# Six of twelve weight-chunk subtractions moved from VectorE to GpSimd

**Profiler page.** One profiled execution on the slowest core, in us unless ns is written; L12 is line 12 of the kernel. 1 busy time (PEld: TensorE's weight loads), 2 busy tenths in 40 slices (PEclk: granted clock), 3 DMA queues, 4 the chain that ended last, 5 costly groups with the idle time before them and its releaser, 6 DMA issues.

```text
span 409.1 us, 5521 instructions; the slowest of 8 cores (404.9 to 409.1 us)
## 1 busy us (share of the span) xinstructions
PE 398.2 (97%) x2075; PEld 338.9 (83%) x2075; DVE 281.0 (69%) x468; ACT 195.6 (48%) x296; POOL 58.4 (14%) x93
## 2 busy tenths in 40 slices
PE   9999999999999999999999999999999899999994
PEld 9999989888677888888888888888888788798783
DVE  3848999999899679736323163257458989989342
ACT  4737966846564343265044251212224876864120
POOL 0002303771020000300022020100000121323000
PEclk9999999999999999999999999999999999999998
DMA  8999865755967595100295412020120532666011
GB/s 233 318 343 316 274 219 199 207 164 168 282 209 218 195 285 203 54 2 0 50 346 170 130 51 89 15 67 10 53 77 26 163 122 70 214 179 225 10 53 52
DMA packets 23987, 61.98 MB, mean 152 GB/s; under 512 B 3084, under 2 KB 8472, under 8 KB 23832
## 3 DMA queue, kind: packets, MB, share of 16 engines
q1 hardware_dynamic: 22808, 60.32, 46.5%
q10 hardware_dynamic: 1152, 1.30, 1.3%
HBM read 55.31 MB, written 4.20 MB: 145 GB/s over the span
## 4 chain that ended last, share of the span: by engine, by line
PE 79%; DVE 8%; issue 4%; ACT 3%; DMA 3%; POOL 1%; SPq 0%; DVEq 0%; POOLq 0%; ACTq 0%
PE banks L1742 50%; PE banks L1854 16%; PE banks L1961 4%; PE banks L1771 3%; PE banks L1824 3%; DVE conv_out L1258 2%; PE banks L1981 2%; DVE scores L1354 2%; PE banks L1755 2%; DMA w_raw<-w_early 2%; DMA conv_back<-conv_spill 2%; DVE w_lo L1173 1%; ACT scores L1017 1%; ACT w_hi L782 1%; DVE probs L1384 1%
## 5 line engine op out<-in xcount | busy, mean ns | idle before, releaser
L1742 PE MATMUL banks<-kv_hi,x_parts 128*128 128x512 f32 x320 | 98.6, 389 | 0.0
L1742 PEld LDWEIGHTS banks<-kv_hi,x_parts 128*128 128x128 f32 x320 | 59.9, 188 | 12.3
L1742 PE MATMUL banks<-kv_lo,x_parts 128*128 128x512 f32 x160 | 62.3, 389 | 0.0
L1854 PE MATMUL banks<-x_parts,kv_hi 128*128 128x512 f32 x192 | 59.5, 391 | 0.0
L1173 DVE TENSOR_TENSOR w_lo<-w_raw,w_hi 128x1024 fp32r<-128x1024 f32 x36 | 43.2, 1220 | 9.0 <-ACT w_hi L782 6.7
L1258 DVE SCALAR_TENSOR_TENSOR conv_out<-conv_in,small_all,conv_out 128x256 f32<-128x256 f32 x120 | 49.0, 477 | 0.0
L782 ACT CAST w_hi<-w_raw 128x1024 fp32r<-128x1024 f32 x32 | 32.8, 1051 | 21.9 <-DMA w_raw<-w_early 21.7
L1854 PEld LDWEIGHTS banks<-x_parts,kv_hi 128*128 128x128 f32 x192 | 35.7, 188 | 7.5
L1854 PE MATMUL banks<-x_parts,kv_lo 128*128 128x512 f32 x96 | 37.4, 389 | 0.0
L1742 PEld LDWEIGHTS banks<-kv_lo,x_parts 128*128 128x128 f32 x160 | 30.0, 188 | 6.2
L1742 PE MATMUL banks<-w_hi,own_hi 128*128 128x512 f32 x80 | 32.0, 400 | 1.3 <-DVE w_lo L1173 1.3
(11 more groups left out here) (182 smaller groups left out, 759.5 us busy)
## 6 DMA issues: line engine op xcount, KB each, us to landing
w_raw<-w_early SPq DMA_DIRECT2D x32, 512.0 KB, 6.2
x_raw<-x_cols SPq DMA_DIRECT2D x16, 512.0 KB, 4.5
late_raw<-w_late SPq DMA_DIRECT2D x12, 512.0 KB, 5.2
kv_raw<-w_early SPq DMA_DIRECT2D x8, 512.0 KB, 13.5
rows_early<-x_rows SPq DMA_DIRECT2D x8, 512.0 KB, 4.4
rows_late<-x_rows SPq DMA_DIRECT2D x8, 512.0 KB, 6.3
w_raw<-w_early SPq DMA_DIRECT2D x8, 256.0 KB, 7.3
b_raw<-w_early SPq DMA_DIRECT2D x4, 512.0 KB, 13.7
```

The lines of the kernel that those rows point to most:

```text
L1742: done = nc.tensor.matmul(out, a, w, start=first and part == 0, stop=last and part == 2)
L1854: done = nc.tensor.matmul(out.rearrange("p (a b n) -> p a b n", a=2, b=2), w[:, k, cols], x, start=k == 0 and part == 0, stop=k == KD - 1 ...
```

**Old kernel.**

| what | value |
|---|---|
| time before, median of 3 runs | 409.4 us (409.25 to 410.0) |
| profiled execution, slowest core | 409.1 us span (cores 404.9 to 409.1) |
| PE busy | 398.2 us (97%) |
| DVE (VectorE) busy | 281.0 us (69%), 468 instructions |
| ACT (ScalarE) busy | 195.6 us (48%) |
| POOL (GpSimd) busy | 58.4 us (14%), 93 instructions |
| late_lo subtraction on DVE, median of 12 | 1218 ns |
| late_hi cast on ACT, median of 12 | 1047 ns |

**Computes.**

```python
h = rmsnorm(x, norm_pre_g)
u_c, z_c, q, k, v, z_a, g = split_cols(h @ w_in)
y_c = conv_branch(u_c, z_c, ...)                 # GLU, causal conv of width 31, layernorm, swish, projection
o = diff_attention(q, k, v, lam, lambda_init, subln_g)
    # per block of 128 queries and head: p = softmax(map 0) - lam * softmax(map 1); p @ v; rmsnorm per head
y_a = (o * silu(z_a)) @ w_attn_proj
gates = sigmoid(g)
mixed = gates[0] * y_c + gates[1] * y_a
out = mixed @ w_out
x = x + rmsnorm(out, norm_post_g)
```

**Change tried.** Chunks 4 to 9 are subtracted by GpSimd, with a semaphore of its own, in GpSimd's list of reciprocal norms: chunk 4 behind that of step 1, chunk 5 behind that of step 2, chunks 6 and 7 behind that of step 5, chunks 8 and 9 behind that of step 6. Chunks 0 to 3, 10 and 11 stay with VectorE at their places. TensorE waits for the semaphore of the engine that makes the chunk. Formula, data and buffers are the same.

```diff
@@ -229,6 +229,8 @@
 LATE_BY_STEP = {4: 1, 5: 2}
 LATE_IN_STEP = {2: (1,), 3: (2, 3), 4: (4,), 5: (5,), 7: (6, 7), 8: (8, 9), 9: (10, 11)}
 DISTANCE_STEPS = 4 * SEQ // BANK
+
+POOL_LATE = (4, 5, 6, 7, 8, 9)
 
 
 
@@ -451,7 +453,7 @@
     coef_step, probs_ready = sem("coef_step"), sem("probs_ready")
     o_ssq_ready, o_step, o_rstd_ready = sem("o_ssq_ready"), sem("o_step"), sem("o_rstd_ready")
     late_loaded = [sem(f"late_loaded{u}") for u in range(LATE_CHUNKS)]
-    late_hi_ready, late_lo_ready = sem("late_hi_ready"), sem("late_lo_ready")
+    late_hi_ready, late_lo_ready, late_lo_pooled = sem("late_hi_ready"), sem("late_lo_ready"), sem("late_lo_pooled")
     post_g_loaded, gate_back_loaded = sem("post_g_loaded"), [sem(f"gate_back_loaded{i}") for i in range(OWN)]
     conv_back_loaded, x_own_loaded = [sem(f"conv_back_loaded{i}") for i in range(OWN)], sem("x_own_loaded")
     attn_hi_ready, mixed_ready, mixed_hi_ready = sem("attn_hi_ready"), sem("mixed_ready"), sem("mixed_hi_ready")
@@ -480,7 +482,10 @@
 
     def wait_late_split(engine, chunk):
 
-        engine.wait_ge(late_lo_ready, chunk + 1)
+        if chunk in POOL_LATE:
+            engine.wait_ge(late_lo_pooled, POOL_LATE.index(chunk) + 1)
+        else:
+            engine.wait_ge(late_lo_ready, len([n for n in range(chunk + 1) if n not in POOL_LATE]))
 
     def wait_used(engine, n):
 
@@ -1155,12 +1160,24 @@
             nc.gpsimd.tensor_tensor(o_rstd[:, s:s + 1], o_var[:, s:s + 1], minus_half[:, 0:1], ALU.pow)\
                 .then_inc(o_rstd_ready, 1)
 
-        for s in range(2, STEPS):
-            if s >= 3:
-                make_out_rstd(s - 3)
-
+        def split_late(n):
+
+            pool.wait_ge(late_hi_ready, n + 1)
+            nc.gpsimd.tensor_tensor(late_lo[n][:, :], late_raw[n][:, :], late_hi[n][:, :].bitcast(F32), ALU.subtract)\
+                .then_inc(late_lo_pooled, 1)
+
+        for s in range(STEPS - 5):
+            make_out_rstd(s)
+            if s >= 1:
+                split_late(POOL_LATE[s - 1])
+        make_out_rstd(STEPS - 5)
+        make_out_rstd(STEPS - 4)
         make_out_rstd(STEPS - 3)
+        split_late(POOL_LATE[2])
+        split_late(POOL_LATE[3])
         make_out_rstd(STEPS - 2)
+        split_late(POOL_LATE[4])
+        split_late(POOL_LATE[5])
         make_out_rstd(STEPS - 1)
         for i in range(OWN):
             pool.wait_ge(out_step, i + 1)
@@ -1687,21 +1704,15 @@
 
         copy_attention(0)
         split_attention(0)
-        split_late(4)
-        split_late(5)
         invert_sum(STEPS - 1)
         set_coefficient(STEPS - 1)
         subtract_maps(STEPS - 1)
         gate_out(STEPS - 2)
-        split_late(6)
-        split_late(7)
         dve.wait_ge(gate_back_loaded[0], 32)
         dve.wait_ge(conv_back_loaded[0], 16)
         mix(0, 0)
         mix(0, 1)
-        split_late(8)
         split_mixed(0)
-        split_late(9)
         split_late(10)
         split_late(11)
         gate_out(STEPS - 1)
```

**Effect.** The kernel now needs 1.4% more time.

The kernel takes 415.68 us (414.99 to 416.68) against 409.7 us before (the median of four executions, one more than in the table of before): 1.0143 times as long, 95% interval 1.0123 to 1.0163. The profiled execution took 414.99 us, with a span of 413.2 us on its slowest core, core 1; the cores spanned 409.6 to 413.2.

What follows compares the result with a forecast made beforehand. TensorE was taken to bound the kernel's end, with 0.62 us to gain. About 0.6 us lost in the tail and 0.6 us in collisions gave 409.4 + 1.2 = 410.6 us, range 408.7 to 412.8.

Steps and rivals of the forecast that it cites:

- TensorE's one wait of 0.62 us: Before the transposes of the first mixed tile's second half: TensorE's only idle time there, the most to be gained, 0.15%.
- The mixing: Chunks 8 and 9 run over both additions of conv_back; the second ends at 372.3 to 372.9 instead of 371.9, losing 0.4 to 1.0 us.
- the sum: About 0.6 us in the tail plus some 0.6 us for collisions in the attention steps: 409.4 + 1.2 = 410.6 us.
- The two collisions in the attention steps: Chunks 4 and 5 may get between VectorE's operations near 334.2 and 340.9; about 1.5 to 2 us each, even odds.
- partial delay: Likeliest case for chunks 4 and 5 in the attention steps, put into the forecast at some 0.6 us.
- a one-column GpSimd operation: Took 2.78 us instead of 0.34 while VectorE ran three SBUF subtractions; taken to mean long GpSimd subtractions hold up VectorE likewise.
- VectorE keeping the port: At chunks 4 and 5 in the attention steps: if VectorE keeps the port, both chunks cost nothing.
- Chunks 6 and 7: At about 357.4 to 362.2 they meet VectorE operations that read PSUM, and cost nothing.
- The other side: GpSimd always yields, VectorE mixes 2 us earlier, TensorE's wait vanishes with small waits elsewhere: 408.6 us; faster overall given 0.14.

**Why the prediction was wrong.**

The main cause: GpSimd's subtractions, which read SBUF, shut out VectorE's operations that take both inputs from SBUF. Collisions at three places cost 5.1 us of the measured 6.0 us: 2.0 us at the map subtractions of step 3 (chunk 4; the pair took 4.60 us instead of 2.47), 2.1 us at those of step 4 (chunk 5; 3.35 us instead of 1.28) and 1.1 us at the mixing (chunks 8 and 9; the two additions took 3.5 us instead of 1.4 on the slowest core, of which an earlier start gave a part back). With GpSimd writing zeros at the same places instead of reading, the kernel took 408.4 us, 0.1% less than before, within the measurement, and all these operations had their old lengths.

- **What bounds the end, and what could be gained.** The forecast said that TensorE's one wait of 0.62 us was all that the change could win. The size is about right: with the six subtractions on GpSimd but held back until these operations of VectorE were through, the wait was gone and the stretch from the negated maximum of step 6 to the last result rows took 57.7 us instead of 58.1; with zeros written instead it took 57.3. In the changed kernel the wait grew to 1.69 us.
- **The mixing.** The forecast had the second addition end 0.4 to 1.0 us late, because chunks 8 and 9 lie over both. It was 1.1 us, by the medians of the cores, where the sum had 0.6. The mechanism was right, and the term was a little small.
- **The two collisions in the attention steps: the step that failed.** The forecast expected chunks 4 and 5 to meet VectorE in these two steps and priced each collision at 1.5 to 2 us, but gave even odds to each, took a "partial delay" as the likeliest case and put 0.6 us into the sum; even odds on two such prices are already worth 1.5 to 2 us together. Both happened, in full, on all eight cores: 4.1 us. The forecast loss was 1.2 us and the measured one 6.0, and 3.5 of the 4.8 us between them lie here. The only row of the forecast that bears on who waits was a one-column GpSimd operation that had waited through three VectorE subtractions in a row (2.78 us), and VectorE keeping the port was given as the other case. The long subtractions fared otherwise: chunk 4 waited for the first map subtraction only and went ahead of the second, and chunk 5, for which the forecast looked to VectorE's own late subtraction, began 0.14 us before the map subtraction ahead of that one. Why the one-column operation did not get in between two VectorE operations and chunk 4 did, the runs do not settle. Both stages were on the path to the end, so nothing of it was given back: with chunks 4 and 5 alone on GpSimd the kernel took 413.8 us, and the 4.1 us stood unchanged at the end.
- **The clock: missing from the sum.** Behind the new waits TensorE's granted clock fell on some cores and not on others. On the slowest core of the profiled execution a stretch behind waits of 0.95 and 1.18 us was granted 0.70 on the mean, and that core ended 1.0 us behind the median; the other seven had the same waits at 1.00. With chunks 6 to 9 alone on GpSimd, cores at the full clock lost about 1.35 us at the mixing, those whose clock fell behind the mixing 1.6 us more, and the kernel took 411.84 us. The 0.9 us between 5.1 and 6.0 fits this: over the timed executions the slowest core spanned 2.1 us more than the median core on the mean, against 1.2 for the kernel before. No run held the clock and kept the waits, so its share is not measured by itself, and that the clock makes up the 0.9 us is argued, not shown.
- **Chunks 6 and 7.** The forecast said that they cost nothing. One operation of VectorE beside them, the negated maximum on two columns, went from 0.15 to 0.81 us, and ScalarE's exponentials wait for it; with chunks 6 to 9 alone, the map subtractions of step 7 began 0.5 us later. TensorE was busy with the projections meanwhile, so nothing of it shows at the end.
- **The other side.** The case in which GpSimd always yields, 408.6 us, did not arise, but its time is that of the kernel in which GpSimd reads nothing.

The rule that fits is in the Trainium skill, "SBUF — State Buffer", section "Who interferes with whom": a VectorE instruction with two SBUF inputs contends with a GpSimd instruction that reads SBUF and not with one that only writes it, and whichever issues first holds the port for its whole length. The traces here agree on what contends: a pair of map subtractions took 4.60 us against a subtraction and 2.47 against writes, and a VectorE operation with one input in PSUM took 1.22 us beside a GpSimd subtraction of 2.38. On the order chunk 5 agrees: begun first, it ran its usual 2.40 us while the map subtraction took 3.35 instead of 1.28. Where both engines stand waiting, the rows go both ways: chunk 4 went ahead of the second map subtraction, the one-column operation of 2.78 us waited for VectorE twice more.

Moved off the collisions, with the same six subtractions on GpSimd, the kernel took 410.18 us, 0.3% more than before. There the norm of step 2 came later, behind chunk 4, and VectorE waited 0.77 us for it. So neither the amount of GpSimd's work nor its duration made the loss of 6 us, only what it ran beside.

**What to carry to other kernels.**

Before work goes from VectorE to GpSimd, list for each moved instruction which VectorE operations run in the same stretch and where their inputs lie: here those with two in SBUF lost up to 2.1 us to a GpSimd instruction of 2.4 us, those with one in PSUM nothing (a two-column operation with its one tensor input in SBUF lost 0.7). Where such an overlap falls on a stretch in which VectorE sets the pace, put the full price into the sum, not an average over who may win. An engine that does little still has deadlines: work put ahead of a short operation that another engine waits for (here the reciprocal norm) is paid there.

**What the runs showed of the hardware that was not expected.**

- The negated maximum, two columns with one tensor input in SBUF, took 0.81 us beside a GpSimd subtraction instead of 0.15. It was held up though it has no second tensor input. Beside GpSimd's writing of zeros, which reads nothing, it still took 0.37 to 0.39 us on six cores and 1.27 on two. The runs don't settle what it waited for.
- GpSimd waits for VectorE too: with the subtractions held back until the collisions were past, its one-column o_eps took 1.31 us behind chunk 4 when VectorE's subtraction of chunk 2 was running, against 0.34 us as a rule.
- With chunks 6 to 9 alone on GpSimd, TensorE waited 1.95 to 2.01 us for the additions on all eight cores; behind that wait the granted clock fell on four of them and not on the other four (1.96 us on core 2, which fell, 1.97 on core 1, which did not). The slowest core decides the time, so such a wait costs more than its own length as soon as one core falls. Behind the wait of 1.69 us that the changed kernel has there, no core fell in its profiled execution.
